# Sixteen more tokens of a retrieval layer taken by gathered rows instead of densely

## The edit

176 tokens of layer 1 are dense instead of 192. The 16 tokens between are taken by sixteen more gathers, each for 16 tokens times 8 experts, one in each of turns 14 to 29. They have a row buffer (`gbuf3`), a sum (`yg3`) and weights (`ga3`) of their own; the token rows (`h2e`, `h2x`) are transposed in the route stage; indices and gate values are copied into place by sixteen small DMAs, for which GpSimd waits before its work of the gates stage. At the end the sum is folded into the output by one more matmul for each of the eight column blocks.

```diff
+DENSE1, EXTRA = 176, 16
 def dense_tokens(l):
-    return DENSE if l < DEPTH - 1 else 192
+    return DENSE if l < DEPTH - 1 else DENSE1
+def turns_of(l):
+    last = NK // RING - 1
+    if l < DEPTH - 1:
+        return ((0, last, None),)
+    return (0, IN_ROUTE, None), (IN_ROUTE, AHEAD - IN_ROUTE, 0), (AHEAD, IN_ROUTE + EXTRA - AHEAD, AHEAD - IN_ROUTE), (IN_ROUTE + EXTRA, last - IN_ROUTE - EXTRA, None)
 ...
+        gbuf3 = sb("gbuf3", [P, 2 * DM], on=over)
 ...
 # SyncE, in the route stage's loads
                         for j in range(AHEAD):
                             load(u + WQ_UNITS + mod_units(st) + j, a["experts"][l, RING * j][:, 0:DM])
+                            if j == IN_ROUTE + RING - 1:
+                                sp.wait_ge(gidx_ready, 2)
+                                mine = slice(DENSE1 - P, HALF)
+                                for s in range(P // EXTRA):
+                                    part = slice(EXTRA * s, EXTRA * (s + 1))
+                                    sp.dma_start(gidx2[part, 0:EXTRA], gidx[mine, part]).then_inc(more_in, 16)
+                                    sp.dma_start(gval2[part, 0:EXTRA], gval[mine, part]).then_inc(more_in, 16)
 ...
 # GpSimd, gates stage
                     pool.wait_ge(gidx_ready, l + 1)
                     if l == DEPTH - 1:
+                        pool.wait_ge(more_in, 32 * SLOTS + 32 * (P // EXTRA))
                         for t_ in (gidx, gval):
                             pool.dma_start(t_[0:HALF, first:NK], t_[HALF:P, 0:NK - first]).then_inc(shift_in, 16)
 ...
                             for m in range(2):
                                 gather(l, m)
+                            if l:
+                                gather_extra(0)
 ...
 # GpSimd, expert loop
                     for k in range(2, gathers(l)):
                         pool.wait_ge(acc_done, gathers_before(l) + k - 1)
                         gather(l, k)
+                        j = k // 2 - IN_ROUTE
+                        if l and k % 2 == 0 and 0 < j < EXTRA:
+                            pool.wait_ge(more_acc, NK // SLOTS + j)
+                            gather_extra(j)
 ...
 # TensorE, gates stage: the last groups carry two pieces of an up pass
                             group(n, 0)
-                            chunk(IN_ROUTE + n // KD, n % KD)
+                            more = n - (dense_tokens(l) // 4 - KD // 2)
+                            for m in (n,) if more < 0 else (n + more, n + more + 1):
+                                chunk(IN_ROUTE + m // KD, m % KD)
 ...
 # VectorE, expert loop
+                    def dot_extra(j):
+                        dve.wait_ge(more_rows[0], 16 * (NK // SLOTS // 2 + 1) + j * 16)
+                        v.scalar_tensor_tensor(gbuf3[:, 0:DM], gbuf3[:, 0:DM], 1.0, h2x[:, :], ALU.mult, ALU.mult, accum_out=ga3[:, bass.ds(j, 1)]
+                                               ).then_inc(more_dot, 1)
+                    def add_extra(j):
+                        dve.wait_ge(more_gw, NK // SLOTS + 1 + j)
+                        dve.wait_ge(acc_zero, 4)
+                        dve.wait_ge(more_acc, NK // SLOTS + j)
+                        v.scalar_tensor_tensor(yg3[:, :], gbuf3[:, DM:2 * DM], ga3[:, bass.ds(j, 1)], yg3[:, :], ALU.mult, ALU.add
+                                               ).then_inc(more_acc, 1)
 ...
                         elif k % 2:
                             add_row(k // 2, i)
+                        elif extra is not None:
+                            (dot_extra if k == first else add_extra)(i + extra)
 ...
 # TensorE, output
                             pe.transpose(o[:, 0:P], yout[:, 0, s_], ident)
-                            mm(o[:, P:P + 64], yout[:, 1, s_], pair, True, True)
+                            mm(o[:, P:DENSE1], yout[0:2 * half, 1, s_], pair1[0:2 * half, :], True, True)
+                            mm(o[:, DENSE1:DENSE1 + EXTRA], yg3[:, s_], extra, True, True)
                             last = mm(o[:, P + 64:256], yg[:, s_], pair, True, True)
```

More of the change, by code:

```diff
@@ L436, in build_program @@
         first = ExitStack()
[L437 to L442, removed]
+        h2b = sb("h2b", [P, KD, DENSE1], on=first)
+        idxB = sb("idxB", [P, 3, DENSE1], on=first)
+        wB = sb("wB", [P, 2, 2 * DENSE1], F32R, on=first)
+        whB, wlB = wB[:, :, 0:DENSE1], wB[:, :, DENSE1:2 * DENSE1]
+        act_ahead = sb("act_ahead", [P, AHEAD, DENSE1], on=first)
+        ga3 = sb("ga3", [P, EXTRA], on=first)
         first.close()
@@ L454, in build_program @@
         over = ExitStack()
-        act_more = sb("act_more", [P, AHEAD - IN_ROUTE, 192], on=over)
-        over.close()
-        over = ExitStack()
         h2x = sb("h2x", [P, DM], on=over)
+        lend = ExitStack()
+        actB = sb("actB", [P, 2, DENSE1], on=lend)
+        lend.close()
         actA = sb("actA", [P, 2, DENSE], on=over)
@@ L461, in build_program @@
         zeros = sb("zeros", [P, P], on=lend)
+        sb("yout_space", [P, 256], on=lend)
+        yg3 = sb("yg3", [P, DM], on=lend)
         lend.close()
@@ L472, in build_program @@
         last_.close()
-        gateB = sb("gateB", [P, NK, 192], on=over)
+        gateB = sb("gateB", [P, NK, DENSE1], on=over)
+        gbuf3 = sb("gbuf3", [P, 2 * DM], on=over)
+        gaB = sb("gaB", [P, NK // 2], on=over)
+        sel = sb("sel", [P, HALF], on=over)
         over.close()
@@ L499, in build_program @@
         h2d = sb("h2d", [P, KD, P], on=over)
+        h2e = sb("h2e", [P, KD, P], on=over)
         over.close()
@@ L873, in _ @@
                     experts_begin(l)
+                    sp.wait_ge(hot_pool, groups_before(st))
+                    sp.dma_start(sel[:, :], a["pairs"]).then_inc(mcst_in, 16)
                     load_in(l, RING)
@@ L900, in gather_more, with gather_extra @@
                                         bass.IndirectOffsetOnAxis(gidx2[:, j:j + 1], 0)).then_inc(more_rows[j % 2], 16)
+            def gather_extra(j):
+                pool.indirect_dma_start(gbuf3[:, :], None, a["expert_rows1"],
+                                        bass.IndirectOffsetOnAxis(gidx2[:, j:j + 1], 0)).then_inc(more_rows[0], 16)
             for st in stages:
@@ L1464, in _ @@
                         last.then_inc(rows_ps, 1)
+                    if l == DEPTH - 1:
+                        pe.wait_ge(h2d_ready, 3)
+                        for c in range(KD):
+                            last = pe.transpose(ps[:, c // 4, (c % 4) * P:(c % 4) * P + P], h2e[:, c, :], ident)
+                        last.then_inc(more_ps, 1)
                     if st == ("route", 0, 0):
@@ L1477, in ups_ahead @@
                             for c in range(KD):
-                                last = mm(ps[:, 6 + j % 2, 0:192], ring[:, v % RING, c * P:(c + 1) * P], h2b[:, c, :], c == 0, c == KD - 1)
+                                last = mm(ps[:, 6 + j % 2, 0:DENSE1], ring[:, v % RING, c * P:(c + 1) * P], h2b[:, c, :], c == 0, c == KD - 1)
                             last.then_inc(used[v % RING], 1)
@@ L1512, in chunk @@
                             pe.wait_ge(ahead_act, j - 1)
-                        last = mm(ps[:, CHUNK_BANKS[j % 2], 0:192], ring[:, v % RING, c * P:(c + 1) * P], h2b[:, c, :], c == 0, c == KD - 1)
+                        last = mm(ps[:, CHUNK_BANKS[j % 2], 0:DENSE1], ring[:, v % RING, c * P:(c + 1) * P], h2b[:, c, :], c == 0, c == KD - 1)
                         if c == KD - 1:
@@ L1531, in _ @@
                     h2, _, _, _, wh, wl = peer_tiles(l)
-                    whole, both = D // P, wB if l else wA2
+                    whole, half, both = D // P, D % P, wB if l else wA2
                     pe.wait_ge(pick_col, routes_by(l))
@@ L1579, in down @@
                             t_ = slice(tb * P, (tb + 1) * P)
-                            low = wl[:, k % 2, HALF + tb * P:HALF + (tb + 1) * P]
+                            low = wl[:, k % 2, half + tb * P:half + (tb + 1) * P]
                             for q, (w_, val) in enumerate(((wh[:, k % 2, t_], hi), (wh[:, k % 2, t_], lo_), (low, hi))):
@@ L1583, in down @@
                                     prev, last = last, mm(ps[:, 2 * tb + n, :], w_, val[:, n * 512:(n + 1) * 512], False, end and q == 2)
-                        for q, (w_, val) in enumerate(((both[:, k % 2, D - HALF:D], lo_), (both[:, k % 2, D - HALF:D + HALF], hi))):
+                        for q, (w_, val) in enumerate(((both[:, k % 2, D - half:D], lo_), (both[:, k % 2, D - half:D + half], hi))):
                             for n in range(2):
@@ L1619, in _ @@
                     if l:
+                        pe.wait_ge(more_acc, NK // SLOTS + EXTRA)
                         pe.wait_ge(y_copied, 5)
+                        pe.wait_ge(mcst_in, 16 * (DEPTH + 1))
+                        pair1, extra = sel[:, 0:DENSE1 - P], sel[:, DENSE1 - P:HALF]
                         for d in range(KD):
@@ L2029, in _ @@
                             scores_out(k)
```

(63 more changed lines are left out.)

## What the kernel has to compute

```python
def block(tb):
    ...
    act = gelu(einsum('td,thkd->thk', tb, expert_u[idx]))
    w = gate * act
    return einsum('thk,thkd->td', w, expert_v[idx])
```

## The kernel as it stood

| | us |
|---|---|
| median of 3 runs | 2745.89 (2743.76 to 2746.36) |
| profiled execution's own time | 2748.51 |
| its span | 2746.7 |
| TensorE (PE) busy over the span | 2625.8 (96%) |
| VectorE (DVE) busy | 2259.3 (82%) |
| ScalarE (ACT) busy | 1200.0 (44%) |
| GpSimd (POOL) busy | 476.5 (17%) |

### One profiled run, no edit

One profiled execution on the slowest core, in us unless ns is written; L12 is line 12 of the kernel. 1 busy time (PEld: TensorE's weight loads), 2 busy tenths in 40 slices (PEclk: granted clock), 3 DMA queues, 4 the chain that ended last, 5 costly groups with the idle time before them and its releaser, 6 DMA issues.

```text
span 2746.7 us, 48607 instructions
## 1 busy us (share of the span) xinstructions
PE 2625.8 (96%) x16791; PEld 2279.9 (83%) x16791; DVE 2259.3 (82%) x4474; ACT 1200.0 (44%) x2189; POOL 476.5 (17%) x428
## 2 busy tenths in 40 slices
PE   7999999888899999999999999999999999999998
PEld 5878887566788888888888887888979888888887
DVE  6478664999899999999999997797789877777676
ACT  5234442226854444444444445334526533333333
POOL 0000000003532333333332330000004211111010
PEclk9999999887999999999999999999999999999999
DMA  6523322554499999999999994333444699999985
GB/s 269 227 79 103 119 77 107 217 196 163 145 348 366 386 388 388 388 388 385 381 366 369 361 362 154 113 129 112 160 161 134 243 337 333 340 343 332 322 320 210
DMA packets 172367, 708.89 MB, mean 258 GB/s; under 512 B 17088, under 2 KB 50528, under 8 KB 124896
## 3 DMA queue, kind: packets, MB, share of 16 engines
q1 hardware_dynamic: 134480, 431.60, 42.5%
q0 software_dynamic: 37776, 275.83, 27.1%
HBM read 690.61 MB, written 16.65 MB: 257 GB/s over the span
## 4 chain that ended last, share of the span: by engine, by line
PE 84%; DVE 8%; DMA 4%; ACT 3%; issue 2%; SPq 0%; DVEq 0%; ACTq 0%
PE ps L969 83%; DMA ring<-in_w_mod 2%; DMA ring<-in_w_front 1%; DMA gate_scratch<-spill 1%; DVE hot L2803 1%; DVE elo L2274 0%; DVE hot L2800 0%; DVE loP L2343 0%; DVE gst L2498 0%; PE ps L1129 0%; DVE hot L2796 0%; DVE rs L2234 0%; ACT hiP L1672 0%; DVE topi L2685 0%; DMA mcst<-in_mixer_consts 0%
## 5 line engine op out<-in xcount | busy, mean ns | idle before, releaser
L894 POOL DMA_INDIRECT gbuf<-in_expert_rows,gidx x192 | 277.1, 1443 | 1095.7 <-DVE yg L2856 1079.0
L969 PE MATMUL ps<-h2a,ehi 128*128 128x320 f32 x2048 | 453.0, 309 | 0.0
L2186 ACT ACTIVATE ehi<-ring 128x1024 fp32r<-128x1024 f32 x256 | 271.1, 1059 | 396.3 <-PE ps L969 353.0
L2868 DVE TENSOR_TENSOR elo<-ring,ehi 128x1024 fp32r<-128x1024 f32 x256 | 313.6, 1225 | 138.9 <-ACT ehi L2186 136.3
L969 PE MATMUL ps<-ehi,wA 128*128 128x512 f32 x1280 | 376.5, 392 | 3.5 <-DVE wA L2903 3.5
L969 PE MATMUL ps<-h2b,ring 128*128 128x192 f32 x2048 | 358.9, 326 | 1.2 <-ACT act_ahead L2059 1.2
L969 PEld LDWEIGHTS ps<-h2a,ehi 128*128 128x128 f32 x2048 | 347.7, 188 | 10.3
L969 PEld LDWEIGHTS ps<-h2b,ring 128*128 128x128 f32 x2048 | 337.3, 190 | 10.7 <-issue 1.5
L969 PE MATMUL ps<-h2a,elo 128*128 128x320 f32 x1024 | 316.4, 309 | 0.0
L969 PEld LDWEIGHTS ps<-ehi,wA 128*128 128x128 f32 x1280 | 235.5, 188 | 53.8 <-DVE wA L2903 3.7
L2846 DVE SCALAR_TENSOR_TENSOR gbuf<-gbuf,h2n 128x1024 f32<-128x1024 f32 x192 | 234.1, 1219 | 27.2 <-DMA gbuf<-in_expert_rows,gidx 21.2
(11 more groups left out here) (447 smaller groups left out, 4814.4 us busy)
## 6 DMA issues: line engine op xcount, KB each, us to landing
ring<-in_experts SPq DMA_DIRECT2D x512, 512.0 KB, 6.7
ring<-in_w_mod SPq DMA_DIRECT2D x48, 1024.0 KB, 6.7
ring<-in_w_side SPq DMA_DIRECT2D x24, 1024.0 KB, 5.0
ring<-in_w_front SPq DMA_DIRECT2D x12, 1024.0 KB, 7.5
ring<-in_w_merge SPq DMA_DIRECT2D x16, 768.0 KB, 4.3
ring<-in_w_q SPq DMA_DIRECT2D x12, 1024.0 KB, 7.3
gate_scratch<-spill SPq DMA_DIRECT2D x40, 256.0 KB, 2.0
gateA<-gate_scratch SPq DMA_DIRECT2D x16, 640.0 KB, 8.5
```

The source lines that it names most:

```text
L894: pool.indirect_dma_start(gbuf[:, k % 2, :], None, a[f"expert_rows{l}"], bass.IndirectOffsetOnAxis(gidx[:, at:at + 1], 0)).then_inc(gather ...
L969: return pe.matmul(out, w, x, start=start, stop=stop, **k)
L2186: act.activation(ehi[:, 2 + k % 2, :], ring[:, (u + k) % RING, DM:2 * DM], ACT.Copy).then_inc(vhi_ready, 1)
L2868: v.tensor_tensor(elo[:, r, DM:2 * DM], ring[:, r, DM:2 * DM], ehi[:, 2 + b, :].bitcast(F32), ALU.subtract).then_inc(vlo_ready, 1)
```

## Forecast, written ahead of the run

The prediction took layer 1's expert loop to be bound by TensorE; 9 us gained, 8 lost, 4 gained, 2 gained and 1 lost in the tail made 6 us less, 2740 us, between 2727 and 2757.

## Measured

Run time went up by 0.69%.

The changed kernel takes 2763.67 us (median; 2759.7 to 2769.69) against 2745.66 us before: a ratio of 1.0069, with a 95% interval of 1.0048 to 1.0089. It is slower by 18 us. The profiled execution took 2759.7 us, the lowest of the changed kernel's four, with a span of 2757.9 us (before 2748.51 and 2746.7), so its trace shows 11.2 us of the difference.

What follows compares the result with a forecast made beforehand.

Steps and rivals of the forecast that it cites:

- a wait that the prediction saw: Gates stage: GpSimd waits for sixteen small index copies before its first group, expected to eat the perhaps 4 us saved there.
- four groups fewer: Gates stage: four of its 48 groups drop out, a gain of perhaps 4 us, expected to be eaten by the copy wait.
- The longer tail: End of the kernel, after the expert loop: 1 us lost.
- a gain of 7 us: Layer 1's expert loop in all: 9 us gained, 8 lost, 4 gained, and 2 gained in the last two turns.
- Turns 0 to 13: Expert loop's turns before the extra gathers: shorter up passes return 0.66 us a turn, 9 us gained.
- turns 20 to 29: Expert loop, one up pass longer, 19.7 us a turn before: each keeps about 0.4 us, 4 us gained.
- the last turns: Expert loop's last two turns: 2 us gained.
- the closed loop of gather, dot, add and next gather: Turns 14 to 29: the one-buffer third gather makes each cycle need 18.5 to 20 us.
- The loss of 8: Turns 14 to 19, 17.04 us each before: the one-buffer loop costs about 1.5 us a turn, 8 in all.
- 9 to 10.8: Extra gathers of turns 14 to 29: landing time in us, a term of the one-buffer loop's 18.5 to 20 us.
- the loop of one buffer at 20.5 us a turn: All sixteen turns: costs 20 us in turns 14 to 19, 8 in 20 to 29, about 2762 us; slower overall 0.27.

## Afterwards

### Why the prediction was wrong

The prediction was 2740 us, faster by 6; the kernel took 2763.7 us, slower by 18 (ratio 1.0069).

**The main cause is a wait that the prediction saw and sized at 4 us: it cost 13.7, and 15.2 with the slow start behind it.** Before the gates stage GpSimd now waits for sixteen copies of indices and gate values of 1 KB each. The prediction let them eat the 4 us that four groups fewer should give, and no more. SyncE starts them behind a load in its queue, 3 us after the indices are ready, and then one after another, mostly at 0.63 us each; the last lands 1.7 us after its issue. From the transposes of the picks to the first group it took 18.5 us instead of 4.8. Nothing hides this: VectorE is at most four groups ahead, ran out of buffers and stood still for 15.6 us, TensorE for 15.3, and in the 4 us after that TensorE's granted clock was 0.57. The four groups left out gave 4.5 us, about as forecast, so the net loss is 10.8 us where 0 was written. The experiment that shows it: with the same copies and all other work, but the wait moved from GpSimd's first group to its fifteenth, the loop began 15.2 us sooner and the kernel took 2745.6 us, the time of the kernel before (ratio 0.9995, 0.9985 to 1.0005).

**The longer tail was sized at 1 us and cost 6.8.** The eight matmul calls that fold the extra sum into the output take about 1.9 us (from the copy of the last row block of tokens to the end it took 19.6 us with the clock up, 17.7 before). The other 4.9 us are TensorE's clock: in the profiled execution it was granted 1.00 until 4.5 us past the loop's end and 0.50 for most of what followed. With useless matmuls in the 1.5 us pause of TensorE before the output, the clock stayed at 1.00 and that stretch took 19.6 us instead of 24.5. The eight added calls as such do not explain the fall: without them it still fell, and with such calls put into the kernel before it did not, in one profile each. Why that kernel's pause of about the same length passes without a fall is open. In the changed kernel's loop, too, the clock fell after one wait of 2.0 us of TensorE and not after waits of 1.8 and 2.1 us.

**The expert loop's sum came out as predicted in the one profile, but by luck: its terms were off both ways, and in other runs the sum is smaller.** Predicted was a gain of 7 us, measured in the profile 6.7. Turns 0 to 13, marked by TensorE's own instructions, gave 5.1 us instead of 9. An up pass got shorter by 0.19 us (a unit goes from 4.90 to 4.71), which is 0.57 a turn, but the turn fell only from 17.04 to 16.67: TensorE's waits for VectorE's weights grew in these turns from 3.1 to 5.7 us, and these 0.19 us a turn are nearly all of the rest. Turns 14 to 19 lost 6.9 us, turns 20 to 29 gained 7.5 instead of 4, and the last turns gained 1.2 instead of 2. For turns 14 to 19 the mechanism was right: the closed loop of gather, dot, add and next gather takes 18.6 us a turn, predicted 18.5 to 20, and with the transfers of fifteen of the sixteen gathers taken out and VectorE's dots and adds kept, 16.9. (The loss of 8 that was written belongs to the low end of that range; its middle would have cost 13. The gathers landed after 8.5 us, where 9 to 10.8 was put.) In four other runs with the loop unchanged, turns 14 to 29 took 302.2 to 304.1 us, against 298.5 in the profile of the changed kernel and 300.5 before. So in those runs the loop gains only 1 to 3 us in all; the difference is about what the median lies above the profiled execution (4 us).

The way to a slower end that the prediction named, the loop of one buffer at 20.5 us a turn, came near the time (2762 us) by luck, by a mechanism that did not happen: the sixteen turns took 18.6 to 18.8 us. With both side costs removed, the wait moved and the pause filled, the kernel takes 2742.3 us (ratio 0.9975, 0.9966 to 0.9985), 5.5 us under the kernel before beside it. That is close to the 6 foreseen, but not by its terms: in the profile of that kernel the gates stage gives 4.6 us, where 0 was written, the loop 1.1, where 7 was, and the end takes 2.0.

### What to carry to other kernels

A chain of small copies costs its issue times in sequence plus one landing, and that sum goes on the critical path, less what the other engines have in their buffers, if one engine of a lockstep stage waits for it at its start (here 13.7 us of it did): count the copies, multiply by the issue time in the trace, and put the wait where its consumer is. When a stage is fed by several engines, the run-ahead of the others is bounded by their buffers, so compare the delay with that before writing it off against a saving. Price a short tail by the clock that it will be granted, not only by its instructions.

### What the runs showed of the hardware

One small copy from on-chip memory to on-chip memory of 16 partitions held SyncE's queue for 0.58 to 0.59 us in fourteen cases of sixteen, at a pitch of mostly 0.63 us, and the last landed 1.67 us after its issue; a load of 512 KB just ahead of them held the queue for 0.33 us. TensorE's granted clock fell from 1.00 to 0.50 after a pause of only 1.5 us and some 3 us of thin matmuls, though TensorE had been busy, nearly without a break, for over 200 us ahead of it; in the kernel before it stayed at 1.00 after a pause of 1.4 us and such matmuls. In the loop it fell once after a wait of 2.03 us and stayed at 1.00 after waits of 1.83 and 2.13 us, so in these traces the length of a pause alone does not tell whether it falls. In turns 20 to 29 DMA ran at 388 GB/s with a share of 0.99 while TensorE was busy throughout; those turns took 186.9 us, and 187.6 with fifteen of the sixteen extra gathers taken out at 334 GB/s, so the traffic did not slow TensorE there.
